# Second group of the down projection: other places for its sums, other times for its residual rows

### What is the reference?

```python
def rmsnorm(x, g):
    xf = x.astype(F32)
    y = xf * lax.rsqrt(jnp.mean(xf * xf, axis=-1, keepdims=True) + RMS_EPS)
    return (y * g.astype(F32)).astype(x.dtype)

f = (jax.nn.gelu(a, approximate=True) * b) @ ffn_w_down      # 5632 -> 2048
x = x + (gate_f * rmsnorm(f, g_post_f)).astype(x.dtype)
```

### What does the change do?

The sums of the second group go to `f1`, 256 f32 columns in each of 40 rows of `actA` and `actB`, in the tokens of the first group, whose matmuls are over by then. Its residual rows are loaded into `f`, one tile at a time from the end of the second step on, once the first group's store of that tile has ended. The first group's factors are formed tile by tile; three of its five final sums come before the second group's first step on VectorE, one after that step and one after the next. The loads of residual rows and of the second gain row stand ahead of the stores on SyncE.

```diff
-    m.xm5 = mem.at(R3, [128, 5, D], F32, "xm5")
+    doneA = mem.at(R3, [128, 16, T // 2], F32, "doneA")
+    doneB = mem.at(R4, [128, 25, T // 2], F32, "doneB")
+    m.f1 = [doneA[:, 8 * k:8 * k + 8, 0:256] if k < 2 else doneB[:, 8 * (k - 2):8 * (k - 2) + 8, 0:256] for k in range(5)]
...
 # ScalarE
             if grp:
-                q.wait_ge(*at(f"d_f{k}", 0))
-            act(m.f[:, k, cc * 512:(cc + 1) * 512], m.pbank[b][:, :], AF.Square, ...)
+                dst, src = m.f1[k][:, 2 * cc:2 * cc + 2, :], m.pbank[b][:, :].rearrange("p (a c) -> p a c", c=256)
+            else:
+                dst, src = m.f[:, k, cc * 512:(cc + 1) * 512], m.pbank[b][:, :]
+            act(dst, src, AF.Square, ...)
...
-                    if grp == 1 and cc == 3:
-                        root(5 + k)
+                    if cc == 3:
+                        root(grp * 5 + k)
...
-            if grp == 0:
-                for k in range(5):
-                    root(k)
...
 # VectorE
+        def first_out(k):
+            q.wait_ge(*at(f"d_x{1 if k == 1 else 0}", "ffn", k))
+            v.scalar_tensor_tensor(m.f[:, k, :], m.f[:, k, :], m.rsm[:, k:k + 1], m.xg[1 if k == 1 else 0][:], ALU.mult, ALU.add)...
+
+        def last_out(k, parts):
+            ti = 5 + k
+            q.wait_ge(*at(f"d_f{k}", "x"))
             n = D // parts
             for i in range(parts):
+                x = m.f[:, k, i * n:(i + 1) * n].rearrange("p (a c) -> p a c", c=256)
+                v.scalar_tensor_tensor(x, m.f1[k][:, i * n // 256:(i + 1) * n // 256, :], m.rsm[:, ti:ti + 1], x, ALU.mult, ALU.add)...
...
         for grp in range(2):
             for cc in range(4):
                 for k in range(5):
                     scaled(grp, cc, k, (nb + k) % 8)
-                    if grp == 1 and cc == 3:
-                        q.wait_ge(*at(f"d_f{k}", "x"))
-                        out(grp, k, m.xm5[:, k, :], 2 if k < 4 else 4)
+                    if cc == 3:
+                        factor(grp, k)
+                        if grp:
+                            last_out(k, 2 if k < 4 else 4)
                 nb = (nb + 5) % 8
-            if grp == 0:
-                for k in range(5):
-                    q.wait_ge(*at(f"d_x{k % 2}", "ffn", k))
-                    out(grp, k, m.xg[k % 2], 1)
+                if (grp, cc) == (0, 3):
+                    for k in range(3):
+                        first_out(k)
+                if (grp, cc) == (1, 0):
+                    first_out(3)
+                if (grp, cc) == (1, 1):
+                    first_out(4)
...
 # SyncE
         for k in range(5):
             q.wait_ge(*at("v_out", k, 0))
+            if k == 1:
+                self.sp.dma_start(out=m.gf[1][:], in_=self.row(3)).then_inc(*fill("d_gain", "ffn", 1))
+            elif k < 4:
+                self.xgload(k + 2 if k == 0 else k + 1)
             self.sp.dma_start(out=y[k * 128:(k + 1) * 128, :], in_=m.f[:, k, :]).then_inc(*fill(f"d_f{k}", 0))
-            if k + 2 < 5:
-                self.xgload(k + 2)
-        self.sp.dma_start(out=m.gf[1][:], in_=self.row(3)).then_inc(*fill("d_gain", "ffn", 1))
-        q.wait_ge(*at("p_dn", 1, 3, 1, 4))
         for k in range(5):
-            self.sp.dma_start(out=m.xm5[:, k, :], in_=d.xmd[(5 + k) * 128:(6 + k) * 128, :]).then_inc(*fill(f"d_f{k}", "x"))
+            q.wait_ge(*at("p_dn", 1, 1 + (5 + 2 * k) // 6, (5 + 2 * k) % 6, 4))
+            q.wait_ge(*at(f"d_f{k}", 0))
+            self.sp.dma_start(out=m.f[:, k, :], in_=d.xmd[(5 + k) * 128:(6 + k) * 128, :]).then_inc(*fill(f"d_f{k}", "x"))
```

More of the change, by code:

```diff
@@ L1622, in square @@
             if grp:
-                q.wait_ge(*at(f"d_f{k}", 0))
-            act(m.f[:, k, cc * 512:(cc + 1) * 512], m.pbank[b][:, :], AF.Square, accum_out=m.ssq[:, ti, cc:cc + 1])._wait_ge(
-                *at("p_dn", grp, cc, 5, k)).then_inc(*up("a_fsq", grp, cc, k))
+                dst, src = m.f1[k][:, 2 * cc:2 * cc + 2, :], m.pbank[b][:, :].rearrange("p (a c) -> p a c", c=256)
+            else:
+                dst, src = m.f[:, k, cc * 512:(cc + 1) * 512], m.pbank[b][:, :]
+            act(dst, src, AF.Square, accum_out=m.ssq[:, ti, cc:cc + 1])._wait_ge(*at("p_dn", grp, cc, 5, k)).then_inc(*up("a_fsq", grp, cc, k))
         def root(ti):
@@ L2223, in scaled, with factor @@
             q.wait_ge(*at("d_gain", "ffn", s))
-            v.tensor_tensor(m.f[:, k, cs], m.pbank[b][:, :], m.gf[s][:, cs], ALU.mult)._wait_ge(*at("a_fsq", grp, cc, k)).then_inc(*up("v_f", grp, cc, k))
-        def out(grp, k, src, parts):
+            dst, src, gain = m.f[:, k, cs], m.pbank[b][:, :], m.gf[s][:, cs]
+            if grp:
+                dst, src, gain = m.f1[k][:, 2 * cc:2 * cc + 2, :], src.rearrange("p (a c) -> p a c", c=256), gain.rearrange("p (a c) -> p a c", c=256)
+            v.tensor_tensor(dst, src, gain, ALU.mult)._wait_ge(*at("a_fsq", grp, cc, k)).then_inc(*up("v_f", grp, cc, k))
+        def factor(grp, k):
             ti = grp * 5 + k
@@ L2229, in out @@
             v.reciprocal(m.rsm[:, ti:ti + 1], m.rsm[:, ti:ti + 1])._wait_ge(*at("a_rsq", "ffn", ti)).then_inc(*up("v_rr", "ffn", ti))
+        def first_out(k):
+            q.wait_ge(*at(f"d_x{1 if k == 1 else 0}", "ffn", k))
+            v.scalar_tensor_tensor(m.f[:, k, :], m.f[:, k, :], m.rsm[:, k:k + 1], m.xg[1 if k == 1 else 0][:], ALU.mult, ALU.add)._wait_ge(
+                *at("v_rr", "ffn", k)).then_inc(*up("v_out", k, 0))
+        def last_out(k, parts):
+            ti = 5 + k
+            q.wait_ge(*at(f"d_f{k}", "x"))
             n = D // parts
             for i in range(parts):
-                hs = slice(i * n, (i + 1) * n)
-                v.scalar_tensor_tensor(m.f[:, k, hs], m.f[:, k, hs], m.rsm[:, ti:ti + 1], src[:, hs], ALU.mult, ALU.add)._wait_ge(
+                x = m.f[:, k, i * n:(i + 1) * n].rearrange("p (a c) -> p a c", c=256)
+                v.scalar_tensor_tensor(x, m.f1[k][:, i * n // 256:(i + 1) * n // 256, :], m.rsm[:, ti:ti + 1], x, ALU.mult, ALU.add)._wait_ge(
                     *at("v_rr", "ffn", ti)).then_inc(*up("v_out", ti, i))
@@ L2620, in ups, with xgload @@
         pass
-    def xgload(self, ti):
-        self.sp.dma_start(out=self.m.xg[ti % 2][:], in_=self.d.xmd[ti * 128:(ti + 1) * 128, :]).then_inc(*self.fill(f"d_x{ti % 2}", "ffn", ti))
+    def xgload(self, k):
+        i = 1 if k == 1 else 0
+        self.sp.dma_start(out=self.m.xg[i][:], in_=self.d.xmd[k * 128:(k + 1) * 128, :]).then_inc(*self.fill(f"d_x{i}", "ffn", k))
     def downs(self):
```

### What did one profiled run look like?

How to read it: one execution, slowest core, us unless ns; L and a number is a source line. 1 busy time by engine, 2 the same in 40 slices (tenths; PEclk the granted TensorE clock), 3 DMA queues, 4 the chain that set the end, 5 groups by cost and what they waited for, 6 DMA issues and landing times.

```text
span 2823.5 us, 38712 instructions; the slowest of 8 cores (2810.2 to 2823.5 us)
## 1 busy us (share of the span) xinstructions
PE 2644.1 (94%) x14659; PEld 1405.8 (50%) x14904; DVE 1407.4 (50%) x2942; ACT 962.3 (34%) x1989; POOL 203.7 (7%) x320
## 2 busy tenths in 40 slices
PE   7888999998899989999998989999999999999798
PEld 2445444444555555555554445555555555444343
DVE  5778666567888882222214555555555555101103
ACT  4556455555233321111113344444444444101001
POOL 2234000000000000000000000000000000000000
PEclk9898999999999999999999999999999999999999
DMA  9983657554655456332347423333333333767968
GB/s 198 197 181 99 122 107 125 105 110 87 117 102 100 96 104 110 68 64 50 67 85 191 149 60 60 60 60 60 60 60 62 63 64 65 148 116 128 229 112 224
DMA packets 65905, 301.27 MB, mean 107 GB/s; under 512 B 6123, under 2 KB 22027, under 8 KB 36156
## 3 DMA queue, kind: packets, MB, share of 16 engines
q0 software_dynamic: 31536, 208.88, 43.5%
q1 hardware_dynamic: 34188, 89.91, 9.7%
HBM read 470.88 MB, written 36.75 MB: 180 GB/s over the span
## 4 chain that ended last, share of the span: by engine, by line
PE 79%; DVE 9%; DMA 5%; issue 3%; ACT 3%; DVEq 0%; SPq 0%; ACTq 0%; POOL 0%; POOLq 0%
PE pb L686 47%; PE pb L1235 11%; PE pb L902 10%; PE pb L1183 3%; DMA xg0x<-xmd 2%; PE pb L730 2%; PE pb L772 1%; PE pb L1088 1%; DMA ring<-wmg 1%; PE pb L1087 1%; DMA adec1x<-decb 1%; DMA ring<-wout 1%; PE pb L830 1%; PE pb L817 1%; DMA ring<-wdn 1%
## 5 line engine op out<-in xcount | busy, mean ns | idle before, releaser
L686 PE MATMUL pb<-h,ring 128*128 128x512 bf16 (+1 forms) x4141 | 763.3, 345 | 13.7 <-DVE h L1769 5.6
L686 PEld LDWEIGHTS pb<-h,ring 128*128 128x128 bf16 x4224 | 415.1, 98 | 361.1 <-issue 13.1
L686 PE MATMUL pb<-hT,ring 128*128 128x512 bf16 (+1 forms) x2252 | 425.7, 344 | 14.5 <-DVE mrowL L2126 7.1
L686 PEld LDWEIGHTS pb<-hT,ring 128*128 128x128 bf16 x2304 | 224.6, 98 | 199.8 <-issue 18.1
L902 PE MATMUL pb<-ring,hT 128*128 128x512 bf16 x1241 | 285.9, 382 | 4.6 <-ACT Gn L1406 1.4
L1235 PE MATMUL pb<-ring,actB 128*128 128x512 bf16 x979 | 223.4, 382 | 5.8 <-DMA ring<-wdn 4.8
L902 PEld LDWEIGHTS pb<-ring,hT 128*128 128x128 bf16 x1280 | 122.3, 99 | 144.9 <-issue 13.3
L2224 DVE TENSOR_TENSOR f<-pb,gf0x 128x512 f32<-128x512 f32 x32 | 21.9, 690 | 284.0 <-ACT f L1624 284.0
L1235 PEld LDWEIGHTS pb<-ring,actB 128*128 128x128 bf16 x1000 | 98.3, 98 | 125.1 <-issue 8.8
L1612 ACT ACTIVATE uraw<-pb 128x512 f32<-128x512 f32 (+1 forms) x264 | 137.3, 520 | 57.6 <-DVE ob L1969 26.7
L1183 PE MATMUL pb<-ring,merged 128*128 128x512 bf16 x625 | 141.4, 384 | 15.9 <-DMA ring<-wout 11.0
(11 more groups left out here) (404 smaller groups left out, 3575.0 us busy)
## 6 DMA issues: line engine op xcount, KB each, us to landing
ring<-wada POOLq DMA_DIRECT2D x48, 1024.0 KB, 11.1
ring<-wup POOLq DMA_DIRECT2D x44, 1024.0 KB, 8.3
ring<-wdn POOLq DMA_DIRECT2D x40, 1024.0 KB, 10.0
ring<-wqkvg POOLq DMA_DIRECT2D x16, 1024.0 KB, 15.3
ring<-wmg POOLq DMA_DIRECT2D x16, 1024.0 KB, 9.8
ring<-whyA POOLq DMA_DIRECT2D x8, 1024.0 KB, 18.2
ring<-wmb POOLq DMA_DIRECT2D x16, 512.0 KB, 11.7
ring<-wout POOLq DMA_DIRECT2D x8, 1024.0 KB, 15.7
```

Source lines behind the costliest of these rows:

```text
L686: last = self.pe.matmul(out, l, x, start=(i == 0), stop=(i == len(pairs) - 1))
```

### How fast was the old version?

| | before |
|---|---|
| median of 3 runs | 2823.45 us (2822.45 to 2824.2) |
| profiled execution: span of its slowest core, core 2 | 2823.5 us |
| spans of the eight cores in it | 2810.2 to 2823.5 us |
| TensorE busy (share of the span) | 2644.1 us (94%) |
| chain that ended last | PE 79%, DVE 9%, DMA 5%, issue 3%, ACT 3% |

### What was predicted before the run?

It took TensorE to bound the down projection, with two stalls in the second group: 2823.45 us less 25.6 us of stalls, plus 2 us for late weight pieces, gives 2800 us, between 2796 and 2810.

### What happened to the run time?

Run time stayed within half a per cent, down by 0.48%.

| | before | after |
|---|---|---|
| median of 20 runs | 2824.61 us | 2811.66 us |
| ratio, 95% interval | | 0.9952 (0.9939 to 0.9965) |
| profiled execution: span of its slowest core | 2823.5 us (core 2) | 2809.9 us (core 3) |
| second group on eight cores, first to last matmul | 206.3 to 215.4 us | 200.1 to 203.2 us |

Runs in the chip's slow state enter the median times, here and in the experiments, but no ratio. By the ratio the change is worth 13.6 us of 2824.61; the two medians differ by 12.95 us. The forecast was 2800 us, at most 2810.

A forecast was written before the change was run, and what follows sets the result against it.

The forecast's parts named there:

- VectorE's wait was the larger stall: Second group, 2620 to 2680 us: final sums awaiting reloads delay the gain product that frees a bank; some 18 us, removed.
- only one reload is left in front: Second group's first gain product: only tile 2's reload stands ahead; even a 32 us wait ends before the bank is wanted.
- a second stall of some 7 us: Second group: the last weight piece takes 15.4 us beside five residual loads issued together; spreading them removes some 7 us.
- late weight pieces cost 2 us: Second group: the same bytes must pass in a shorter time, so 2 us is left for late pieces.
- the two stalls: Second group: TensorE's bank wait and late last weight piece, together 25.6 us with the lowered clock; both go.
- Its first stall: Second group, 2620 to 2680 us: VectorE's order holds back a bank; about 84 of 275 matmuls missing, some 18 us.
- the tail: From the last matmul to the end of the kernel: stays at 7.8 us.
- the ring of three slots by itself: Second group, experiment's rival: the ring itself makes pieces late; still 198 to 203 us without other transfers; no chance given.
- writes into the tiles that TensorE reads: Second group, experiment's rival: VectorE and ScalarE writes slow TensorE; still 198 to 203 us; no chance given.

### Why was the prediction wrong in size and right in direction?

**The main cause of the measured gain is the order on SyncE: the reload of residual rows now stands ahead of the store instead of behind it.** VectorE runs its program in order, and before the change the second group's first gain product, which frees a bank, stood behind final sums that waited for these reloads, so that TensorE waited 7.6 to 13.2 us for the bank. Moving only the loads (and the second gain row's) ahead of the stores in the kernel before gave a ratio of 0.9968 (0.9953 to 0.9983), some 9 us; on the slowest core the first reload then took 16.3 us instead of 23.4 us, and that gain product started 61.0 us behind the group's start instead of 67.8 us. The whole change gave 0.9952 (0.9939 to 0.9965), 13.6 us. With the old order of sums and loads and all the rest of the change the kernel took 2822.38 us, ratio 0.9993 (0.9983 to 1.0004): nothing that can be measured.

**That VectorE's wait was the larger stall: right, but it was taken too large.** The forecast counted all that was missing from TensorE between 2620 and 2680 us, some 18 us, as this stall, and said that it would go. On that core 11.6 us of it were the wait for the bank and 3.8 us were waits for weight pieces. The bank wait went: no core of the changed kernel has one over 0.8 us in the profiled execution. The forecast also read 23.4 and 32.0 us as VectorE's waits for the reloads of tiles 2 and 4. These are the times from issue to landing; VectorE stood 21.0 and 15.4 us for them, and 14.2 us for the one of tile 3 between them.

**That it goes because only one reload is left in front: more than was needed.** With all five sums in front, but the loads ahead of the stores, the kernel took 2811.81 us, ratio 0.9968 (0.9955 to 0.9982). What the separate place for the sums, and moving two sums back, add to the new load order lies between 0.9968 and 0.9952, and these intervals overlap; it is not settled. Sums moved back with the loads left behind the stores were not tried.

**That spreading the residual loads takes away a second stall of some 7 us: wrong.** Issued together again, late in the last step, they gave 2812.77 us, the same within the intervals. On the slowest cores the last two steps took 101.4 us with the loads spread and 100.7 us with them together; with no residual loads at all, on another chip, 95.1 us. So on these cores the 5 MB cost about 6 us in either place. The stretch into which the loads were spread, 2690 to 2770 us, had its DMA engines 0.67 to 0.77 busy before; with the loads in it they were 0.94 to 1.00 busy, and on the slowest core TensorE waited 1.03 us for a piece there and 2.93 us in the last step.

**That late weight pieces cost 2 us: the term that was mis-sized.** It measured 13.1 us on the slowest core: the second group took 203.2 us, and 190.1 us on every core once nearly all of the other transfers of that stretch were left out, which brought the kernel to 2799.67 us. Of the 13.1 us, 8.7 are five waits for pieces. The other 4.4 us are what remains; some 3.6 us of them are the lowered clock, by an estimate from the granted clock of 0.91 in two stretches of 20 us. Waits for pieces were no new stall: on the slowest cores they were 7.8 us before the change and 8.7 us after it. The forecast let them go with the two stalls in which they stood. Its first stall held a wait of 3.0 to 3.8 us for a piece, just ahead of the bank wait, on every core; after the change it was still there, 2.7 to 3.5 us. It saw that the DMA engines were 99% busy in that stall, and left 2 us for it. The same bytes then passed in less time, and a weight piece of 1 MB that took 11.2 us to land before (median) took 15.8 us after.

The sum with the measured terms, slowest core against slowest core of the two profiled executions: 215.3 - 190.1 = 25.2 us of stalls before, 13.1 us left, so 12.1 us gained in the second group, 1.2 us from its earlier start and 0.3 us in the tail, together 13.6 us. Whether the earlier start belongs to the change is not shown; from core to core these starts differ by 6 to 8 us.

Two rivals for the lost part fell with the run that kept nearly only the weights: the ring of three slots by itself, and writes into the tiles that TensorE reads. Whether the shared limit is the core's own DMA engines or the memory behind all eight cores was not tried; all cores make the same transfers at nearly the same time.

### What carries over to other kernels?

Where a load that an engine waits for and a store that nobody needs soon go through one queue, issue the load first; it is one line, and here it was most of the gain. Before pricing a removed stall, split it by what the engine waited for: here a part of it was waits for weight pieces, and they stayed. If the DMA engines are full during the stall, what the stretch takes with only the weight stream running gives the size of what can stay. Moving the residual loads into a stretch whose DMA engines were a quarter to a third free changed nothing that could be measured, as 5 MB filled it; leaving bytes out took the waits away.

### What did the runs show of the hardware?

The first of the reloads of 1 MB was issued 0.4 us behind a store of 1 MB on SyncE's queue before the change and took about 20 to 25 us to land on the eight cores. Issued ahead of the store, it took about 10 to 16 us in the kernel before with that order alone, and 6 to 16 us after the change; on the slowest cores 23.4 us became 16.3 and 15.3 us. The Trainium skill, "DMA: Bandwidth & Descriptors", section "Queues, rings and completion order", says that each DMA engine consumes the descriptors of one queue in ring order; the traces agree for this reload. They show no such gain for the next reload into the same buffer, which stood behind further transfers: with the order alone it took 33.2 us on the slowest core, and 32.0 us before.

Weight pieces of 1 MB landed in 9.7 us (median) in the first group, where nothing else is issued beside them, and in 15.8 us beside loads and stores. The same section says that a DMA engine takes turns between the queues that have work. The traces agree so far as they show it: the piece is slowed by SyncE's transfers though these stand on another queue.

Waits of TensorE of about the same length were followed by a lower clock on some cores and not on others. On the slowest core of the changed kernel, after 3.09 us of standing still, the granted clock averaged 0.91 over 20 us, so that part of the stretch ran at the 1.2 GHz level, and 80 matmuls took 19.11 us instead of 17.43 us. On core 1 of the same execution it was 1.00 over the same 20 us, with a longer wait at their start:

```profile
2643.15 17.43 PE L1237 MATMUL pb<-ring,actA 128*128 128x512 bf16 x80 [3.52 <-DMA ring<-wdn]
```
